# Stick-breaking attention's gate: SiLU from ScalarE's exponential and VectorE's reciprocal

## The chip, the cores and the metric

The kernel runs on one core of a Trainium2 chip. The metric is the device time of one execution in microseconds. TensorE, VectorE (DVE), ScalarE (ACT), GpSimd (POOL) and SyncE (SP, which here issues the DMAs of the weights) run beside one another, each through its own queue in order, and meet by semaphores.

## The reference, cut to what matters

The program computes two blocks on 256 tokens of width 1024: differential and MoBA attention with a mixture of experts, then a Mamba-2 mixer, a stick-breaking attention and two per-layer embeddings. The change lies in the stick-breaking attention of the second block:

```python
def stick_breaking_mixer(h, k, v, norm_g, w_in, q_g, w_out):
    qg = rmsnorm(h, norm_g) @ w_in
    gate = qg[..., SB_WIDTH:]
    ...
        log_keep = jnp.where(strict, jax.nn.log_sigmoid(-z), 0.0)
        suffix = lax.cumsum(log_keep, axis=3, reverse=True) - log_keep
        weights = jnp.where(strict, jnp.exp(jax.nn.log_sigmoid(z) + suffix), 0.0)
        outs.append(jnp.einsum('bhts,bhsd->bhtd', weights.astype(v.dtype), v[:, :, :kend]))
    ...
    return (o * jax.nn.silu(gate)) @ w_out
```

There are 16 heads of width 64. `rmsnorm` scales each token by one number, the token scale, which the kernel applies after the product with the weights: the gate in front of SiLU is the product's value g times the token scale r.

## The kernel before

Tokens lie in two tiles of 128 on the partitions (`t` = 0, 1). Products with large weights are made in three matmuls each, of a high and a low part of both operands: ScalarE copies a weight unit (4 x 128 rows by 512 columns) to its high part (`hi`, line 639), VectorE subtracts to get the low part (`lo`, line 1076), and TensorE multiplies. The order of all this work is written out by hand, per engine.

In the stick-breaking stage the sixteen heads run as a pipeline. Of head h:

- TensorE: `scores` (lines 2069 and 2071, 384 columns of transposed logits in one of four PSUM banks), `suffix` (lines 2078 and 2080, the running sum, added in the same bank), `outputs` (lines 2088 to 2090). In its loop it does `scores(h+2)`, a share of the gate product, `suffix(h)`, `outputs(h-2)`. `suffix(h)` waits for VectorE's softplus of head h.
- ScalarE: `exp(-|z|)` (line 944), the absolute value of head h+1 (line 924), the logarithm (line 948), then the exponential of the masked weights of head h-2 (line 938). After heads 1, 4, 8 and 12 (`SPLIT_AT`) it copies a weight unit's high part, after heads 2 and 11 (`SILU_AT`) it makes half of the gate.
- VectorE: `softplus(h)` (lines 1522 and 1525), `mask(h-1)` (line 1532), `take(h-3)` (line 1539: the head's output times its gate), then, one head after ScalarE's copy, the low part of the same weight unit, so at heads 2, 5, 9 and 13.

The gate product (`gate_part`, line 2054) fills banks 6 and 7 with 512 columns for each token tile. Its first half (heads 0 to 7) is done before head 3, its second half (heads 8 to 15) in shares of six matmuls in the turns of heads 4 to 11; its first matmul and the transposes that reuse the banks (line 1588) wait for `gate_ready`. ScalarE then takes SiLU of the two banks with the token scale as the activation's scale (line 930), and loads the table for exponential and logarithm again (line 932):

```python
for t in range(TT):
    act.activation(gate_b[:, t, 512 * c:512 * c + 512], banks[6 + t][:, :], ACT.Silu,
                   scale=rs[:, 4, t:t + 1]).then_inc(gate_ready, 1)
act.preload_act_table_set("natural_log_exp_and_others")
```

`rs[:, 4, :]` is the token scale of this stage, made by GpSimd (lines 997 to 999) from the sums `ss[:, 4, ...]`.

Of the kernel before, what the change touches and what calls it, by code (L numbers as in the profile page):

```python
# [22 lines left out]
ALU = mybir.AluOpType  # L23
ACT = mybir.ActivationFunctionType
# [5 lines left out]
TT = S // P  # L30
KT = D // P
HD = 64
# [105 lines left out]
def two_blocks(nc, d, out):  # L138
# [4 lines left out]
    with ctx:  # L143
        def sb(name, shape, dt=F32):
            return ctx.enter_context(nc.sbuf_tensor(name, shape, dt))

        def sem(name):
            return ctx.enter_context(nc.semaphore(name))
# [24 lines left out]
        headp = sb("headp", [P, 3, SSM_HEADS])  # L173
        nlam = sb("nlam", [P, 1])
        ss = sb("ss", [P, 6, 2, TT])
        rs = sb("rs", [P, 6, TT])
        wr = sb("wr", [P, KT, 36])
        wdt = sb("wdt", [P, KT, SSM_HEADS])
        counts_i = sb("counts_i", [P, 2], I32)
        banks = [ctx.enter_context(nc.psum_tensor(f"bank{i}", [P, 512], F32)) for i in range(8)]  # L180
# [37 lines left out]
        def cols(ap, n):  # L218
# [90 lines left out]
        gate_b = K(TT, D)  # L309
# [6 lines left out]
        o_b = hn  # L316
# [46 lines left out]
        zz_ps, ln_ready, sp_ready, suf_ps, we_ready, wm_ready, ob_ps, o_ready = map(sem, (  # L363
            "zz_ps", "ln_ready", "sp_ready", "suf_ps", "we_ready", "wm_ready", "ob_ps",
            "o_ready"))
        out_stored, gate_ready = sem("out_stored"), sem("gate_ready")
        rs_ready, hss_ready, hrs_ready, hssb_ready, hrsb_ready, rsd_ready, rsy_ready = map(sem, (
            "rs_ready", "hss_ready", "hrs_ready", "hssb_ready", "hrsb_ready", "rsd_ready", "rsy_ready"))

# [136 lines left out]
        SILU_AT = [2, 11]  # L506
# [99 lines left out]
        def _(act):  # L606
# [120 lines left out]
            for u in range(UNITS + 1):  # L727
# [7 lines left out]
                if 1 <= u <= DIFF_HEADS:  # L735
                    act.wait_ge(pv_ps, u)
                    for t in range(TT):

                        ins = act.activation(sq_a[:, t, 128 * (u - 1):128 * u], banks[5 + (u - 1) % 2][:, 128 * t:128 * t + 128],
                                             ACT.Square, accum_out=ssd[:, u - 1, t:t + 1])  # L740
# [56 lines left out]
            for ci, c in enumerate(XBC_ORDER):  # L797
                act.wait_ge(used_b, 2 * ci + 2)
                for k in range(4):
# [4 lines left out]
                                         scale=ccol[:, 24 * 3 + tile:24 * 3 + tile + 1])  # L804
# [40 lines left out]
            for k in range(8):  # L845
                c, g = k // 4, k % 4
# [3 lines left out]
                for b in range(2):  # L850
                    act.wait_ge(seg_ready, 2 * k + b + 1)
                    v = seg[:, k % 2, 512 * b:512 * b + 512]
# [52 lines left out]
            for n in range(4):  # L905
                half, t = n // 2, n % 2
# [16 lines left out]
                act.wait_ge(zz_ps, h + 1)  # L923
                mark(act.activation(absz[:, h % 2, :], banks[h % 4][:, 0:384], ACT.Abs))

            def gate_silu(c):

                act.wait_ge(used_b, AT_KV + 12 + 2 * c + 2)
                for t in range(TT):
                    act.activation(gate_b[:, t, 512 * c:512 * c + 512], banks[6 + t][:, :], ACT.Silu,  # L930
                                   scale=rs[:, 4, t:t + 1]).then_inc(gate_ready, 1)
                act.preload_act_table_set("natural_log_exp_and_others")

            absolute(0)

# [4 lines left out]
            for h in range(SB_HEADS):  # L940
                if h >= 2:
                    act.wait_ge(sp_ready, h - 1)
                act.wait_ge(act_step, chain[0])
                exped = mark(act.activation(expz[:, h % 2, :], absz[:, h % 2, :], ACT.Exp, scale=-1.0))
                if h + 1 < SB_HEADS:
                    absolute(h + 1)
                act.wait_ge(act_step, exped)
                act.activation(lnz[:, h % 2, :], expz[:, h % 2, :], ACT.Ln, bias=1.0).then_inc(ln_ready, 1)
                if h >= 2:
                    weights(h - 2)  # L950
                if h in SPLIT_AT:
                    hi(H_SOUT + SPLIT_AT.index(h))
                if h in SILU_AT:
                    gate_silu(SILU_AT.index(h))
                if h == 14:
                    turned_hi(6, (0,))
            weights(SB_HEADS - 2)
# [94 lines left out]
        def _(dve):  # L1052
            chain = [0]

            def link(ins):

                chain[0] += 1
                ins.then_inc(dve_step, 1)
                dve.wait_ge(dve_step, chain[0])
# [69 lines left out]
            for i in range(2):  # L1129
                link(dve.tensor_tensor(lamv[:, 2 * i, :], lamv[:, 2 * i, :], lamv[:, 2 * i + 1, :], ALU.mult))  # L1130
                ins = dve.tensor_reduce(lame[:, i:i + 1], lamv[:, 2 * i, :], AX.X, ALU.add)
# [372 lines left out]
            for n in range(4):  # L1504
# [2 lines left out]
                dve.wait_ge(hi_turned2, n + 1)  # L1507
                dve.tensor_tensor(hT2_lo[at], hT2[at], hT2_hi[at].bitcast(F32), ALU.subtract).then_inc(lo_turned2, 1)
            link(dve.memset(ga[:, 0:4], 1.0))
            link(dve.memset(mask3, 0.0))  # L1510
            for at in (0, 256):
                link(dve.tensor_copy(mask3[:, at:at + P], C("strictmask")))
# [14 lines left out]
            def mask(h):  # L1527

                dve.wait_ge(suf_ps, h + 1)
                if h >= 2:  # L1530
                    dve.wait_ge(ob_ps, h - 1)
                dve.tensor_tensor(wz[:, h % 2, :], banks[h % 4][:, 0:384], mask3, ALU.add).then_inc(wm_ready, 1)

            def take(h):

                dve.wait_ge(ob_ps, h + 1)
                dve.wait_ge(gate_ready, 2 if h < SB_HEADS // 2 else 4)
                for t in range(TT):
                    ins = dve.tensor_tensor(o_b[:, t, HD * h:HD * h + HD], banks[4 + h % 2][:, HD * t:HD * t + HD],
                                            gate_b[:, t, HD * h:HD * h + HD], ALU.mult)  # L1540
                ins.then_inc(o_ready, 1)

            for h in range(SB_HEADS):
                softplus(h)
                if h >= 1:
                    mask(h - 1)
                if h >= 3:
                    take(h - 3)
                if h - 1 in SPLIT_AT:
                    lo(H_SOUT + SPLIT_AT.index(h - 1))  # L1550
                if h == 13:
                    turn(6, ga, split=False, halves=(0,))
                if h == 15:
                    low(6, 0)
                    low(6, 1)
# [583 lines left out]
```

## Time and profile before

| | us |
|---|---|
| median of 3 runs | 845.46 |
| lowest, highest | 843.13, 845.96 |
| the profiled execution, its own time | 844.07 |
| its span in the trace | 842.3 |
| TensorE busy (share of the span) | 750.9 (89%) |
| VectorE busy | 425.3 (50%) |
| ScalarE busy | 341.8 (41%) |

The profile is one execution. Its page gives busy times and the chain that ended last: at each step back from the last instruction, to what released it. Shares are averages over stages with different limits. The views used below are the chain in order of time, the timeline of one engine (with the idle time ahead of an instruction and who ended it), groups of instructions by line and shape, and windows with the granted TensorE clock (1.00 is 2.4 GHz, 0.50 is 1.2 GHz). Names such as `arena` and `bank` stand for many tiles, so lines tell more than names.

### The profile page before, as it was taken

How to read it: one execution, taken by the hardware profiler on the slowest of the kernel's cores; microseconds unless marked ns; L12 is line 12 of the kernel's file. 1: busy time of each engine (PE TensorE's matmuls, PEld its weight loads, DVE VectorE, ACT ScalarE, POOL GpSimd, SP SyncE). 2: the span in 40 equal slices, each digit the busy share in tenths (PEclk: the TensorE clock that was granted, in tenths of full speed). 3: DMA queues.
4: the chain of work that ended last, by engine and by line, in shares of the span. 5: the costliest groups of instructions: out<-in, count | busy, mean ns of one | idle time of the engine just before them, and what ended most of it. 6: DMA issues, size and time to landing. Idle time of an engine off the chain costs nothing.

```text
span 842.3 us, 11761 instructions
## 1 busy us (share of the span) xinstructions
PE 750.9 (89%) x4746; PEld 576.0 (68%) x4746; DVE 425.3 (50%) x734; ACT 341.8 (41%) x517; POOL 100.9 (12%) x118
## 2 busy tenths in 40 slices
PE   3999889899986877859999999899998999898997
PEld 2888668656542433439998888567886887676785
DVE  4665654611111101167778555475659655555563
ACT  4654652110000000045656555624456454846351
POOL 0224000000000000010000564520000404000000
PEclk9999999999999988979999999979999999998799
DMA  9968519799999999972545223204654555211101
GB/s 347 378 206 299 200 70 423 306 374 421 403 420 421 421 419 421 393 276 101 199 164 193 96 101 101 73 27 169 226 167 140 198 189 165 96 51 51 41 10 51
DMA packets 59782, 185.48 MB, mean 220 GB/s; under 512 B 4688, under 2 KB 5456, under 8 KB 48336
## 3 DMA queue, kind: packets, MB, share of 16 engines
q1 hardware_dynamic: 59296, 183.62, 57.7%
q10 hardware_dynamic: 432, 1.10, 0.4%
q8 instruction: 38, 0.62, 0.3%
q14 instruction: 16, 0.13, 0.0%
HBM read 183.66 MB, written 1.05 MB: 219 GB/s over the span
## 4 chain that ended last, share of the span: by engine, by line
PE 70%; DMA 11%; DVE 9%; ACT 5%; issue 2%; POOL 2%; SPq 1%; ACTq 0%; DVEq 0%; POOLq 0%
PE bank L1610 11%; PE bank L1612 11%; PE bank L1611 11%; PE bank L1790 4%; DMA x_residual<-in_w_down 3%; DMA ring<-in_w_gate 3%; DMA arena<-in_w_down 3%; PE bank L1885 3%; PE bank L1886 3%; PE bank L1887 3%; PE bank L1764 3%; PE bank L1832 2%; PE bank L1801 2%; PE bank L2054 2%; DVE ring_r L1076 2%
## 5 line engine op out<-in xcount | busy, mean ns | idle before, releaser
L1076 DVE TENSOR_TENSOR ring_r<-ring,ring_r 128x2048 fp32r<-128x2048 f32 x72 | 165.0, 2310 | 47.9 <-ACT ring_r L639 47.8
L1610 PE MATMUL bank<-ring_r 128*128 128x512 f32 x352 | 140.6, 399 | 19.2 <-DVE ring_r L1076 14.4
L639 ACT ACTIVATE ring_r<-ring 128x2048 fp32r<-128x2048 f32 x72 | 136.8, 1914 | 37.0 <-PE bank L1612 32.8
L1612 PE MATMUL bank<-ring_r,hT_r 128*128 128x512 f32 x352 | 138.3, 393 | 0.0
L1611 PE MATMUL bank<-ring_r 128*128 128x512 f32 x352 | 138.0, 392 | 0.0
L1610 PEld LDWEIGHTS bank<-ring_r 128*128 128x128 f32 x352 | 66.8, 190 | 33.5 <-DVE ring_r L1076 14.4
L1612 PEld LDWEIGHTS bank<-ring_r,hT_r 128*128 128x128 f32 x352 | 66.7, 189 | 14.4
L1611 PEld LDWEIGHTS bank<-ring_r 128*128 128x128 f32 x352 | 66.9, 190 | 13.3
L1790 PE MATMUL bank<-ring,arena 128*32 128x256 f32 x640 | 65.2, 396 | 8.9 <-DMA ring<-in_w_gate 8.9
L1338 DVE TENSOR_TENSOR wr<-bank,wr 128x256 f32<-128x256 f32 x8 | 3.4, 425 | 131.0 <-ACT wr L762 131.0
L1790 PE MATMUL bank<-arena 128*32 128x256 f32 x384 | 53.5, 426 | 7.7 <-DMA arena<-in_w_gate 7.7
L997 POOL TENSOR_TENSOR rs<-ss 128x2 f32<-128x2 f32 x6 | 2.4, 407 | 455.9 <-ACT hn L630 455.9
L1885 PE MATMUL bank<-ring_r 128*128 128x256 f32 x192 | 54.8, 286 | 0.1
L1886 PE MATMUL bank<-hT_r,ring_r 128*128 128x256 f32 x192 | 54.5, 284 | 0.0
L1887 PE MATMUL bank<-ring_r 128*128 128x256 f32 x192 | 54.5, 284 | 0.0
L1790 PEld LDWEIGHTS bank<-ring,arena 128*32 128x32 f32 x640 | 31.9, 114 | 31.3 <-DMA ring<-in_w_gate 11.8
L760 ACT ACTIVATE arena<-bank 128x256 f32<-128x256 f32 x8 | 3.1, 384 | 90.7 <-PE bank L1810 90.7
L1610 PE MATMUL bank<-ring_r,arena_r 128*128 128x512 f32 x96 | 38.1, 397 | 0.0
L1612 PE MATMUL bank<-ring_r,arena_r 128*128 128x512 f32 x96 | 37.4, 390 | 0.0
L1611 PE MATMUL bank<-ring_r,arena_r 128*128 128x512 f32 x96 | 37.4, 389 | 0.0
L1416 DVE SCALAR_TENSOR_TENSOR arena<-bank,ccol,arena 128x255 f32<-128x255 f32 (+2 forms) x72 | 29.7, 475 | 15.1 <-ACT arena L801 14.7
L1885 PEld LDWEIGHTS bank<-ring_r 128*128 128x128 f32 x192 | 37.1, 193 | 0.3 <-issue 0.2
(280 smaller groups left out, 1339.4 us busy)
## 6 DMA issues: line engine op xcount, KB each, us to landing
ring<-in_w_up SPq DMA_DIRECT2D x28, 1024.0 KB, 24.1
arena<-in_w_gate SPq DMA_DIRECT2D x20, 1024.0 KB, 21.5
ring<-in_m_in SPq DMA_DIRECT2D x20, 1024.0 KB, 7.4
arena<-in_w_down SPq DMA_DIRECT2D x16, 1024.0 KB, 22.9
ring<-in_w_in SPq DMA_DIRECT2D x12, 1024.0 KB, 12.4
ring<-in_w_gate SPq DMA_DIRECT2D x12, 1024.0 KB, 15.4
ring<-in_m_out SPq DMA_DIRECT2D x8, 1024.0 KB, 5.1
ring<-in_ple_gate SPq DMA_DIRECT2D x8, 1024.0 KB, 5.1
```

Source lines behind the costliest of these rows:

```text
L639: act.activation(w_hi(h, of), ring[:, of.slot(of.split[h]), :], ACT.Copy).then_inc(w_hi_ready, 1)
L1076: dve.tensor_tensor(ring_r[:, slot, :], ring[:, slot, :], w_hi(h, of).bitcast(F32), ALU.subtract)\
L1416: ins = dve.scalar_tensor_tensor(v, src, w, v, ALU.mult, ALU.add)
L1610: pe.matmul(banks[bank0 + t][:, :], a, wh[:, k, :], start=kt == 0, stop=False)
L1611: pe.matmul(banks[bank0 + t][:, :], a, wl[:, k, :], start=False, stop=False)
L1612: ins = pe.matmul(banks[bank0 + t][:, :], b, wh[:, k, :], start=False, stop=kt == n_kt - 1)
L1764: ins = pe.matmul(banks[4 + b][:, P * k:P * k + P], hn[:, t, P * kt:P * kt + P], sel[:, q % 2, t, :], start=t == 0, stop=t == 1)
L1790: ins = pe.matmul(banks[6 + q % 2][SLOTS * e:SLOTS * e + SLOTS, HIDDEN * i:HIDDEN * i + HIDDEN], xg[:, kt, SLOTS * e:SLOTS * e + SLOTS], c ...
L1801: ins = pe.matmul(banks[2 * t + half][:, :], selwT_q[:, P * t:P * t + P], dn[:, 512 * half:512 * half + 512], start=False, stop=False, ski ...
L1885: pe.matmul(bank, wh, hT_hi[:, kt, :], start=kt == 0, stop=False)
L1886: pe.matmul(bank, wh, hT_lo[:, kt, :], start=False, stop=False)
L1887: ins = pe.matmul(bank, wl, hT_hi[:, kt, :], start=False, stop=kt == KT - 1)
```

## The change

SiLU(x) is x / (1 + exp(-x)). ScalarE now takes only exp(-r g) from the banks, with the negated token scale `nrs` as its scale, and loads no table for it by hand afterwards. VectorE adds one, takes the reciprocal in place and multiplies by g from the bank, in a new function `gate(c)`, called at heads 2 and 11 behind `mask` and ahead of `take` and `lo`. The token scale r, which is missing from that product, comes in where the head's output is multiplied by its gate, as the per-partition scalar of a scalar_tensor_tensor. `nrs` is made once by VectorE, behind a wait for the token scale, in the place of the unused sums. `gate_ready` is now raised by VectorE, and a new semaphore `gexp_ready` by ScalarE.

```diff
--- before.py
+++ after.py
@@ -173,6 +173,7 @@
         headp = sb("headp", [P, 3, SSM_HEADS])
         nlam = sb("nlam", [P, 1])
         ss = sb("ss", [P, 6, 2, TT])
+        nrs = ss[:, 4, 0, :]
         rs = sb("rs", [P, 6, TT])
         wr = sb("wr", [P, KT, 36])
         wdt = sb("wdt", [P, KT, SSM_HEADS])
@@ -363,7 +364,7 @@
         zz_ps, ln_ready, sp_ready, suf_ps, we_ready, wm_ready, ob_ps, o_ready = map(sem, (
             "zz_ps", "ln_ready", "sp_ready", "suf_ps", "we_ready", "wm_ready", "ob_ps",
             "o_ready"))
-        out_stored, gate_ready = sem("out_stored"), sem("gate_ready")
+        out_stored, gate_ready, gexp_ready = sem("out_stored"), sem("gate_ready"), sem("gexp_ready")
         rs_ready, hss_ready, hrs_ready, hssb_ready, hrsb_ready, rsd_ready, rsy_ready = map(sem, (
             "rs_ready", "hss_ready", "hrs_ready", "hssb_ready", "hrsb_ready", "rsd_ready", "rsy_ready"))
 
@@ -923,13 +924,12 @@
                 act.wait_ge(zz_ps, h + 1)
                 mark(act.activation(absz[:, h % 2, :], banks[h % 4][:, 0:384], ACT.Abs))
 
-            def gate_silu(c):
+            def gate_exp(c):
 
                 act.wait_ge(used_b, AT_KV + 12 + 2 * c + 2)
                 for t in range(TT):
-                    act.activation(gate_b[:, t, 512 * c:512 * c + 512], banks[6 + t][:, :], ACT.Silu,
-                                   scale=rs[:, 4, t:t + 1]).then_inc(gate_ready, 1)
-                act.preload_act_table_set("natural_log_exp_and_others")
+                    act.activation(gate_b[:, t, 512 * c:512 * c + 512], banks[6 + t][:, :], ACT.Exp,
+                                   scale=nrs[:, t:t + 1]).then_inc(gexp_ready, 1)
 
             absolute(0)
 
@@ -951,7 +951,7 @@
                 if h in SPLIT_AT:
                     hi(H_SOUT + SPLIT_AT.index(h))
                 if h in SILU_AT:
-                    gate_silu(SILU_AT.index(h))
+                    gate_exp(SILU_AT.index(h))
                 if h == 14:
                     turned_hi(6, (0,))
             weights(SB_HEADS - 2)
@@ -1507,6 +1507,8 @@
                 dve.wait_ge(hi_turned2, n + 1)
                 dve.tensor_tensor(hT2_lo[at], hT2[at], hT2_hi[at].bitcast(F32), ALU.subtract).then_inc(lo_turned2, 1)
             link(dve.memset(ga[:, 0:4], 1.0))
+            dve.wait_ge(rs_ready, 5)
+            link(dve.tensor_scalar(nrs, rs[:, 4, :], -1.0, None, ALU.mult))
             link(dve.memset(mask3, 0.0))
             for at in (0, 256):
                 link(dve.tensor_copy(mask3[:, at:at + P], C("strictmask")))
@@ -1536,14 +1538,26 @@
                 dve.wait_ge(ob_ps, h + 1)
                 dve.wait_ge(gate_ready, 2 if h < SB_HEADS // 2 else 4)
                 for t in range(TT):
-                    ins = dve.tensor_tensor(o_b[:, t, HD * h:HD * h + HD], banks[4 + h % 2][:, HD * t:HD * t + HD],
-                                            gate_b[:, t, HD * h:HD * h + HD], ALU.mult)
+                    ins = dve.scalar_tensor_tensor(o_b[:, t, HD * h:HD * h + HD], banks[4 + h % 2][:, HD * t:HD * t + HD],
+                                                   rs[:, 4, t:t + 1], gate_b[:, t, HD * h:HD * h + HD],
+                                                   ALU.mult, ALU.mult)
                 ins.then_inc(o_ready, 1)
+
+            def gate(c):
+
+                for t in range(TT):
+                    v = gate_b[:, t, 512 * c:512 * c + 512]
+                    dve.wait_ge(gexp_ready, 2 * c + t + 1)
+                    link(dve.tensor_scalar(v, v, 1.0, None, ALU.add))
+                    link(dve.reciprocal(v, v))
+                    dve.tensor_tensor(v, banks[6 + t][:, :], v, ALU.mult).then_inc(gate_ready, 1)
 
             for h in range(SB_HEADS):
                 softplus(h)
                 if h >= 1:
                     mask(h - 1)
+                if h in SILU_AT:
+                    gate(SILU_AT.index(h))
                 if h >= 3:
                     take(h - 3)
                 if h - 1 in SPLIT_AT:
```

## Rows read from the trace of the kernel before

**Rows 1.** The page, part 1: busy time, share of the span and instructions of each engine.

```profile
PE 750.9 (89%) x4746; PEld 576.0 (68%) x4746; DVE 425.3 (50%) x734; ACT 341.8 (41%) x517; POOL 100.9 (12%) x118
```

**Rows 2.** The chain, in order of time, around both gates (start us, us, what).

```profile
728.75 0.68 ACT arena L930
729.45 1.28 ACT L932
730.74 0.52 ACT arena L944
...
760.32 0.65 PE bank L2080 x2
...
764.23 0.65 PE bank L2080 x2
...
769.25 1.28 ACT L932
...
784.67 0.53 PE bank L2078 x2
```

**Rows 3.** Timeline of VectorE (start us, us, line, operation, tiles, shapes, idle before).

```profile
725.75 2.28 DVE L1076 TENSOR_TENSOR ring_r<-ring,ring_r 128x2048 fp32r<-128x2048 f32 x1
732.09 0.56 DVE L1522 SCALAR_TENSOR_TENSOR arena<-bank,arena 128x384 f32<-128x384 f32 x1 [4.05 <-ACT arena L948]
...
769.33 0.36 DVE L1539 TENSOR_TENSOR hn<-bank,arena 128x64 f32<-128x64 f32 x2 [3.17 <-ACT arena L930]
771.89 0.56 DVE L1522 SCALAR_TENSOR_TENSOR arena<-bank,arena 128x384 f32<-128x384 f32 x1 [2.20 <-ACT arena L948]
...
775.30 0.56 DVE L1522 SCALAR_TENSOR_TENSOR arena<-bank,arena 128x384 f32<-128x384 f32 x1 [1.66 <-ACT arena L948]
```

**Rows 4.** Timeline of TensorE, around both gates and at the last heads.

```profile
733.16 0.49 PE L2078 MATMUL bank<-arena,consts 128*128 128x128 f32 x2 [2.71 <-DVE arena L1525]
...
772.96 0.49 PE L2078 MATMUL bank<-arena,consts 128*128 128x128 f32 x2 [2.71 <-DVE arena L1525]
...
774.60 1.91 PE L1588 MATMUL bank<-consts,hn 128*128 128x128 f32 x8
...
781.42 0.80 PE L2078 MATMUL bank<-arena,consts 128*128 128x128 f32 x2 [0.15 <-DVE arena L1525]
...
788.93 0.43 PE L2088 MATMUL bank<-arena 128*128 128x64 f32 x2 [0.32 <-ACT arena L938]
```

**Rows 5.** Timeline of ScalarE, the two SiLU pairs.

```profile
728.16 1.27 ACT L930 ACTIVATE arena<-bank,rs 128x512 f32<-128x512 f32 x2 [3.00 <-PE bank L2054]
...
767.96 1.27 ACT L930 ACTIVATE arena<-bank,rs 128x512 f32<-128x512 f32 x2 [2.88 <-PE bank L2054]
```

**Rows 6.** VectorE's instructions by line and shape: busy us, mean ns, idle before.

```profile
L1453 DVE TENSOR_TENSOR arena<-bank,arena 128x512 f32<-128x512 f32 x8 | 5.5, 686 | 10.8 <-ACT arena L848 6.1 <-issue 4.8
...
L1539 DVE TENSOR_TENSOR hn<-bank,arena 128x64 f32<-128x64 f32 x32 | 5.6, 216 | 4.1 <-ACT arena L930 3.2 <-PE bank L2090 0.8
...
L1185 DVE RECIPROCAL arena<-arena 128x2 f32<-128x2 f32 x12 | 2.0, 163 | 0.7 <-ACT arena L723 0.6
...
L1396 DVE RECIPROCAL arena<-arena 128x64 f32<-128x64 f32 x1 | 0.6, 553 | 0.0
```

**Rows 7.** Line 1365 alone: duration in ns, lowest, median and highest.

```profile
L1365 DVE TENSOR_SCALAR arena<-arena x8: 474/480/1500, 551.4 to 565.6; 128x512 f32<-128x512 f32 x8
```

**Rows 8.** Windows: us, busy time of each engine, granted TensorE clock, DMA share, GB/s.

```profile
650.00:655.00 5.00, 5.00 (x24) 4.14 (x23) 4.74 (x9) 3.15 (x4) 0.00 (x0) 1.00 0.58 177
733.00:734.00 1.00, 0.84 (x3) 0.63 (x4) 1.00 (x5) 1.00 (x3) 0.00 (x0) 0.76 0.00 0
740.00:741.00 1.00, 1.00 (x6) 0.77 (x5) 0.00 (x0) 0.00 (x0) 0.00 (x0) 0.83 0.00 0
774.00:775.00 1.00, 1.00 (x9) 1.00 (x8) 0.00 (x0) 1.00 (x4) 0.00 (x0) 0.74 0.00 0
788.00:789.00 1.00, 0.68 (x6) 0.55 (x5) 0.93 (x5) 0.52 (x1) 0.00 (x0) 0.94 0.00 0
```

## What the change does to the time, predicted before it was run

> **What bounds the kernel now.** I read the shares of busy time first. TensorE is busy 89% of the span, VectorE 50%, ScalarE 41% [rows 1]. These are averages over stages, so they don't price an edit in one stage. The change touches one stage, the sixteen heads of the stick-breaking attention from about 716 to 790 us, so I went on to the chain of waits there, and then to the timelines of VectorE, TensorE and ScalarE around the two places where the gate is made.
>
> From head 4 to head 11 TensorE sets the pace: each head carries six matmuls of the second gate product, and the chain runs through TensorE alone, 3.91 us from one head to the next (760.32 to 764.23) [rows 2]. At the two gates it leaves TensorE. At the first it goes over the second SiLU (728.75), the table load of line 932 (729.45, 1.28 us), the exponential of head 3 (730.74), VectorE's softplus (732.09) and back to TensorE at 733.16, which had stood idle for 2.71 us [rows 2 to 4]. At the second gate it is the same: a load at 769.25 on the chain, and TensorE idle 2.71 us ahead of 772.96 [rows 2, 4]. The other two loads (those of the SiLU itself) lie in the waits of 3.00 and 2.88 us that ScalarE spends on the gate product anyway, so they are off the chain [rows 5].
>
> VectorE in those places: it subtracts a weight unit at 725.75 (2.28 us), is then idle 4.05 us, and starts softplus of head 3 at 732.09. At the second gate it waits 3.17 us for the SiLU, takes head 8 at 769.33, waits 2.20 us more and starts softplus of head 12 at 771.89 [rows 3]. What the reader is to see: each gate has a hole of only 4 to 5 us on VectorE, and its queue is in order.
>
> **What goes.** Two loads for SiLU, off the chain: nothing. Two loads of line 932, on the chain: 1.28 us each, 2.57 us at most. The SiLU over 128x512 becomes an exponential of the same shape with the same kind of scale; I take it at the same 0.68 us [rows 2].
>
> By the Trainium skill, page "ScalarE: Activation LUTs", section "What ACT_TABLE_LOAD costs", a switch costs 2.66 us with a drain, and its rules want functions grouped by table set. The trace shows 1.28 us and the next exponential starting 0.01 us behind it, so it does not show that drain here [rows 2]. By the page's figure the two loads on the chain would be an estimate of 5.3 us.
>
> **What comes on VectorE.** For each half of the gate and each token tile: an addition, a reciprocal and a product, the first two with a wait for their own end.
> - Addition of a constant, 128x512, SBUF to SBUF: the nearest row is L1365, median 0.48 us [rows 7].
> - Reciprocal, 128x512: not in the trace. There is 128x64 at 0.553 us and 128x2 at 0.163 us [rows 6]. The slope between them is 0.390/62 = 6.3 ns an element, and 0.553 + 448 x 0.0063 = 3.37 us. That is the value I take, as it uses the larger row and counts a fixed cost. Its upper bound is the larger row in proportion, 8 x 0.553 = 4.42 us. Its lower bound is a plain pass over 128x512, 0.69 us, by the product's row [rows 6]. The two reciprocal rows speak against that lower bound.
> - Product with a PSUM operand, 128x512: 0.69 us as in L1453 [rows 6].
> - The two waits on the engine's own end: 0.03 us each, an estimate: the exponential at 730.74 starts 0.01 us behind the load's end [rows 2], and a semaphore comes on top.
>
> A token tile costs 0.48 + 3.37 + 0.69 + 0.06 = 4.60 us, a gate 9.23 us with the step between the tiles.
>
> The head outputs change from tensor_tensor to scalar_tensor_tensor with one per-partition scalar, 32 times 0.216 us before [rows 6]. The form itself costs nothing: softplus is one over 384 columns and takes 0.56 us [rows 3], on the line between 0.216 for 64 and 0.686 for 512 columns of tensor_tensor [rows 6]. The scalar that is read per partition I bound by nothing and by a whole tiny instruction, 0.16 us. I take 0.05 us for the one pair that stands between the second gate and a softplus, and nothing elsewhere, as heads 4 to 11 are paced by TensorE. The negated scale is one tiny operation (0.16 to 0.22 us by the smallest rows [rows 6]) at about 651 us, where TensorE is busy 5.00 of 5.00 us and fed ahead [rows 8]: nothing on the path, and 0.2 us if that cover were gone. Its wait for the token scale I price at nothing too: the sums behind that scale come from squares that ScalarE makes ahead of copies which VectorE has already followed at this place in its queue.
>
> **The first gate.** The exponential of the first tile starts where SiLU started, 728.16 [rows 5], and VectorE hears of it 0.68 + 0.03 us later, at 728.87. Gate on VectorE: 728.87 + 9.23 = 738.10. What is queued behind it: first the weight subtraction that now runs at 725.75, in VectorE's hole, since in the code it stands behind the new gate call of head 2. It takes 2.28 us, and the hole that hid it is gone. So softplus of head 3 starts at 740.38, and not at 732.09: +8.3 us. What ScalarE does between 730.74 and that softplus (1.35 us) starts 1.28 us earlier, so its logarithm is ready at 730.8, and the saved load is wasted. TensorE waits for that softplus and resumes at 741.5 in place of 733.16 [rows 4]. The second gate product, which needs banks 6 and 7, waits for the gate, but the gate is done before softplus even starts, so it adds nothing. Heads 4 to 11 are bound by TensorE, so nothing of the 8.3 is won back.
>
> The clock: the granted clock fell to half in the window 733 to 734, just after the idle time, and came back in 740 to 741 [rows 8]. After a longer stop the work behind it is the same, so I take the same loss, with 2 us less or 2 more for where the return falls.
>
> **The second gate,** in times of before: the exponential of the first tile ends at 768.67, the gate at 777.90, then head 8 is taken (0.36 + 0.05), and softplus of head 12 starts at 778.31 in place of 771.89 [rows 3]: +6.4 us. TensorE's suffix product of head 12 moves by the same from 772.96 [rows 4]. Before, it then worked at full clock until the fall in 774 to 775 [rows 8]: suffix and outputs of that turn took 774.60 - 772.96 = 1.64 us [rows 4]. The same pair of steps at half clock took 784.67 - 781.42 = 3.25 us [rows 2, 4]. After 9 us of idle time I expect half clock from the start, 1.6 us more. From there to the suffix product at 781.42 TensorE was occupied but for 0.15 us [rows 4], so 1.45 us pass on. VectorE does not limit there: softplus of head 13 can follow behind one mask and one take, in place of the 3.4 us between 771.89 and 775.30 [rows 3]. From 781.42 on all moves alike, to the last outputs at 788.93 and the clock's return beside them [rows 4, 8]. This gate: 6.4 + 1.45 = 7.85 us.
>
> **The sum.** 8.3 + 7.85 = 16.15 us on the profiled execution's own 844.07 us (842.3 of span): 860.2 us. The median of the runs shown is 845.46, 1.4 above that execution, the lowest 843.13, so the same sum on the median would give 861.6. I stay at the profiled execution and let the range hold the other. A difference of 0.3%, 2.5 us, is about what can be told from no change.
>
> **Rivals.**
> 1. *The reciprocal in proportion to its length*, 4.42 us. Four of them add 4 x 1.05 = 4.2 us: 864.4. For it: the small row may hide a floor that any tiny operation pays (the sizes of 2 all take about 0.16), and then the slope is steeper. Against: a fixed cost exists in every other form. Chance 0.14. The Trainium skill, page "VectorE: DVE Perf Modes", walkthrough of the 8-slice pipeline, says the reciprocal is an iterative divide with a repeat count of 8. At the page's 0.96 GHz this is an estimate of 4.27 us for 512, so it sides with this rival; the 6.3 ns between this case's rows is under its 8.3.
> 2. *The reciprocal at the rate of any other pass*, 0.69 us. A gate is then 3.87 us. First: 728.87 + 3.87 + 2.28 = 735.02, +2.93. Second: 768.67 + 3.87 + 0.41 = 772.95, +1.06, and up to 1.45 for the clock: 848.1 to 849.5. Speaking against it are both reciprocal rows. Chance 0.02.
> 3. *TensorE's clock comes back elsewhere.* The low stretch behind the second gate lasted from 774 to 788 before [rows 8]. If it is broken off after some 5 us, the later suffix and output products run up to twice as fast, and by the pair of 3.25 against 1.64 us two such turns give back 3.2: 857.0. If it reaches into the output product, the same amount is lost: 863.4. Chance 0.20 for both together.
> 4. *The other side: faster.* The mechanism is the path 729.45 and 769.25: if VectorE's gate fits its hole, the loads go and 2.57 us with them, 841.5. The point from which it decides: softplus of head 3 could start at 730.8, and the gate starts at 728.87, so gate and weight subtraction together must be under 1.9 us, but the subtraction alone is 2.28. At the second gate the gate must be under 1.6 us, 0.8 a tile; the addition and the product alone are 1.17. So it can't be had by any row. Chance 0.01.
> 5. *The change doesn't take the loads away*, because the exponential fetches a table of its own. The exponential of line 938 follows a logarithm with no load between, so not likely; and the loads would lie under VectorE's 9 us: still 860.2. Chance 0.02, with the forecast's time.
>
> The forecast itself has 0.60; what is left, 0.01, is no change. Slower by over 0.3%: 0.98; within: 0.01; faster: 0.01.
>
> **The range.** Low end: rival 3's quick return and an addition and steps priced lower, 854. High end: rival 1 with the median's 1.4, 865.8, taken as 866.5 for the clock. Rival 2 stays outside.
>
> **What would show the steps.** Right: four reciprocals of 128x512 near 3.4 us, no table load between 718 and 830 us, softplus of head 3 some 8.3 us later, the weight subtraction directly behind the first gate, TensorE idle about 11 us ahead of the suffix product of head 3 and 9 us ahead of that of head 12, and heads 4 to 11 still at 3.9 us each. Wrong: a reciprocal near 4.3 or under 1 us; softplus of head 3 less late than gate and subtraction say; a head cadence that changes; a low-clock stretch of other length. The prediction would fall if VectorE's gate were off TensorE's path, that is if TensorE had other work in those gaps.

## The result and the profile after

| | before | changed |
|---|---|---|
| median, us | 845.21 (4 runs) | 857.09 (4 runs) |
| lowest to highest | 843.13 to 845.96 | 856.34 to 860.25 |
| the profiled execution, span in the trace | 842.3 | 854.5 |

The ratio is 1.0139, with a 95% interval of 1.0106 to 1.0173: 11.9 us slower. The forecast was 860.2 with a range of 854.0 to 866.5, so it lies on the right side, and 3.1 us too high. As a difference it is further off: +16.15 us were forecast, from the profiled execution's 844.07, and +11.9 were measured, from the median of 845.21. A second measurement of both kernels, below, gave 858.77 against 845.16, 13.6 us slower.

The page of the changed kernel, part 1, which answers to [rows 1]:

```profile
PE 748.5 (88%) x4746; PEld 574.2 (67%) x4746; DVE 444.5 (52%) x747; ACT 336.4 (39%) x513; POOL 100.8 (12%) x118
```

VectorE is busy 19.2 us longer (444.5 against 425.3), ScalarE 5.4 us less. Both are totals over the whole span, and neither is the 11.9 us.

VectorE's timeline around both gates answers to [rows 3]. Line 1551 is the addition, 1552 the reciprocal, 1553 the product, 1524 softplus, 1541 the taking of a head, 1076 the weight subtraction:

```profile
727.01 0.43 DVE L1551 TENSOR_SCALAR arena<-arena 128x512 f32<-128x512 f32 x1 [3.05 <-ACT arena L931]
727.47 3.35 DVE L1552 RECIPROCAL arena<-arena 128x512 f32<-128x512 f32 x1
730.86 0.69 DVE L1553 TENSOR_TENSOR arena<-bank,arena 128x512 f32<-128x512 f32 x1
731.47 0.42 DVE L1551 TENSOR_SCALAR arena<-arena 128x512 f32<-128x512 f32 x1
731.92 3.35 DVE L1552 RECIPROCAL arena<-arena 128x512 f32<-128x512 f32 x1
735.31 0.69 DVE L1553 TENSOR_TENSOR arena<-bank,arena 128x512 f32<-128x512 f32 x1
735.91 2.28 DVE L1076 TENSOR_TENSOR ring_r<-ring,ring_r 128x2048 fp32r<-128x2048 f32 x1
738.11 0.55 DVE L1524 SCALAR_TENSOR_TENSOR arena<-bank,arena 128x384 f32<-128x384 f32 x1
...
775.98 0.43 DVE L1551 TENSOR_SCALAR arena<-arena 128x512 f32<-128x512 f32 x1 [2.52 <-ACT arena L931]
...
785.07 0.47 DVE L1541 SCALAR_TENSOR_TENSOR hn<-bank,rs,arena 128x64 f32<-128x64 f32 x2
785.46 0.55 DVE L1524 SCALAR_TENSOR_TENSOR arena<-bank,arena 128x384 f32<-128x384 f32 x1
...
787.23 0.55 DVE L1524 SCALAR_TENSOR_TENSOR arena<-bank,arena 128x384 f32<-128x384 f32 x1
```

The reader is to see three things. The reciprocal over 128x512 takes 3.35 us. The weight subtraction, which ran in the hole before, stands at 735.91 directly behind the gate, and softplus of head 3 behind it at 738.11. And head 8's taking and softplus of head 12 follow the second gate without a pause.

TensorE's timeline, first gate (line 2085 ends the scores, 2092 starts a suffix product), then second gate and last outputs, answers to [rows 4]:

```profile
728.20 0.38 PE L2085 MATMUL bank<-arena 64*128 64x128 f32 x2
739.18 0.80 PE L2092 MATMUL bank<-arena,consts 128*128 128x128 f32 x2 [10.59 <-DVE arena L1527]
...
746.66 0.63 PE L2092 MATMUL bank<-arena,consts 128*128 128x128 f32 x2
```

```profile
786.52 0.80 PE L2092 MATMUL bank<-arena,consts 128*128 128x128 f32 x2 [8.97 <-DVE arena L1527]
...
801.33 0.43 PE L2102 MATMUL bank<-arena 128*128 128x64 f32 x2 [0.65 <-ACT arena L938]
```

The gaps of 2.71 us have become 10.59 and 8.97 us. ScalarE, at the first gate, has no load left, and the exponential of head 3 follows at once. This answers to [rows 5]:

```profile
726.29 1.26 ACT L931 ACTIVATE arena<-bank,ss 128x512 f32<-128x512 f32 x2 [4.30 <-PE bank L2068]
727.45 0.52 ACT L944 ACTIVATE arena<-arena 128x384 f32<-128x384 f32 x1
```

Windows of 1 us with the granted clock in the column before the DMA share and GB/s, at the four places where it changes. They answer to [rows 8]:

```profile
731.00:732.00 1.00, 0.00 (x0) 0.00 (x0) 0.97 (x3) 0.00 (x0) 0.00 (x0) 0.82 0.00 0
748.00:749.00 1.00, 1.00 (x6) 0.70 (x6) 0.00 (x0) 0.00 (x0) 0.00 (x0) 0.65 0.00 0
779.00:780.00 1.00, 0.00 (x0) 0.00 (x0) 0.96 (x2) 1.00 (x2) 0.00 (x0) 0.71 0.76 293
796.00:797.00 1.00, 1.00 (x6) 0.87 (x6) 0.66 (x2) 0.48 (x2) 0.00 (x0) 0.75 0.00 0
```

Weighed by these windows, the clock was at half from 731.6 to 748.7 and from 779.4 to 796.5. Much of that falls into the idle time, where it costs nothing. Behind the gaps 9.5 us (from 739.18) and 10.0 us (from 786.52) were run at half clock.

**Where the 12.2 us of span are.** The stage is compared from the start of the gate's first exponential or SiLU:

| stretch | before | changed | difference | forecast |
|---|---|---|---|---|
| all ahead of the gate | 728.16 | 726.29 | -1.87 | 0 |
| gate's start to softplus of head 3 | 3.93 | 11.82 | +7.89 | +8.3 |
| from there to the second gate's start | 35.87 | 37.15 | +1.28 | 0 |
| second gate's start to suffix product of head 12 | 5.00 | 11.26 | +6.26 | +6.4 |
| from there to the last outputs | 15.97 | 14.81 | -1.16 | +1.45 |
| the rest | 53.37 | 53.17 | -0.20 | 0 |

The stage itself is 14.3 us longer. The 1.87 us ahead of it arose early: the first weight subtraction behind the experts starts at 361.61 us against 363.49, and the two traces differ by the same 1.87 us when the stage begins. The change touches nothing ahead of 361 us. Over the profiled executions of all kernels here that part differed by up to 6 us, with softplus of head 0 at 717.4 to 723.4 us. So in the experiments I read the stage, from softplus of head 0 to the start of the last outputs, beside the time: 69.65 us before, 83.92 changed.

### The profile page after: what moved, and what is told of

Read it like the earlier page. It is cut to its first block, busy times and chain, and to the rows that moved or that the text cites. A ratio compares the mean times of both kernels' runs of the same rounds, so it can differ in the third digit from the quotient of the medians.

```text
span 854.5 us, 11771 instructions
## 1 busy us (share of the span) xinstructions
PE 748.5 (88%) x4746; PEld 574.2 (67%) x4746; DVE 444.5 (52%) x747; ACT 336.4 (39%) x513; POOL 100.8 (12%) x118
## 4 chain that ended last, share of the span: by engine, by line
PE 66%; DVE 13%; DMA 10%; ACT 5%; POOL 2%; issue 2%; SPq 1%; ACTq 0%; DVEq 0%; POOLq 0%
PE bank L1624 10%; PE bank L1626 10%; PE bank L1625 10%; PE bank L1804 4%; DMA x_residual<-in_w_down 3%; DMA ring<-in_w_gate 3%; DMA arena<-in_w_down 3%; PE bank L1899 3%; PE bank L1900 3%; PE bank L1901 3%; DVE ring_r L1076 3%; PE bank L1778 3%; PE bank L1846 2%; PE bank L1815 2%; PE bank L2068 2%
```

## The experiments

Two theories were open behind the result. One is the prediction's: VectorE's queue. Its rival: the half clock behind TensorE's gaps is what costs, so that what decides is whether there is a gap, not what fills VectorE. The tests first undo single parts of the change, then single parts of either theory. Two of the kernels leave something out and don't compute SiLU: "no reciprocal" leaves out the reciprocal, and "before, loads gone" takes an exponential for the gate and does nothing more to it. Their times price parts and can't be had by a correct kernel.

| kernel | time (median) | before beside it | ratio, 95% interval | stage |
|---|---|---|---|---|
| subtraction ahead of the gate | 856.89 | 844.52 | 1.0141, 1.0120 to 1.0162 | 82.41 |
| no reciprocal | 845.99 | 844.52 | 1.0030, 1.0010 to 1.0050 | 70.35 |
| before, loads gone | 835.72 | 844.52 | 0.9892, 0.9870 to 0.9914 | 61.07 |
| changed, long filler | 862.38 | 844.52 | 1.0215, 1.0189 to 1.0240 | 88.35 |
| before, SiLU one head later | 837.64 | 844.32 | 0.9928, 0.9900 to 0.9955 | 63.44 |
| Exp, Ln, Exp on ScalarE | 837.84 | 844.32 | 0.9932, 0.9906 to 0.9959 | 62.93 |
| changed, short filler | 851.34 | 844.32 | 1.0088, 1.0063 to 1.0114 | 78.04 |
| changed, gate one head later | 851.08 | 844.32 | 1.0086, 1.0058 to 1.0115 | 76.84 |
| changed, again | 858.77 | 845.16 | 1.0175, 1.0150 to 1.0199 | 83.96 |
| changed, loads kept | 858.14 | 845.16 | 1.0159, 1.0134 to 1.0184 | 83.90 |
| subtraction first, again | 857.90 | 845.16 | 1.0143, 1.0122 to 1.0164 | 82.34 |

**The reciprocal alone.**

```diff
-                    link(dve.reciprocal(v, v))
```

> The changed kernel with the reciprocals left out, so the gate is wrong by that factor; addition, product, order and waits stay. If the reciprocal is the term that costs, both gates are done 2 x 3.38 = 6.8 us earlier: TensorE's gap ahead of head 3's suffix product goes from 10.6 to about 3.8 us, that of head 12 from 9.0 to about 2.2 us, and the time to 857.1 - 13.5 = 843.6, with up to 2 us more where the half clock now lasts longer behind the second gate (13.4 us before against 10.2 since it resumed after). If the rest of the gate or the clock is what costs, less than half of the 13.5 us comes back, 850 or more.

TensorE's timeline at the first gate of that kernel:

```profile
733.98 0.80 PE L2091 MATMUL bank<-arena,consts 128*128 128x128 f32 x2 [3.82 <-DVE arena L1527]
```

The gap is 3.82 us, as expected. The stage fell by 83.92 - 70.35 = 13.57 us, four reciprocals of 3.35 us and their waits. The time fell less, from 857.09 to 845.99 (11.1 us), to 0.4 us above the 843.6 to 845.6 that were expected; the parts ahead of the stage differ between executions. So against the kernel before, the reciprocals are the loss, nearly whole. But without them and without the loads the stage is still 0.7 us longer than before. The remaining gap brought the clock down all the same, and head 3 to head 4's suffix product took 7.49 us, against 7.18 before.

**The loads alone.**

```diff
-                    act.activation(gate_b[:, t, ...], banks[6 + t][:, :], ACT.Silu,
+                    act.activation(gate_b[:, t, ...], banks[6 + t][:, :], ACT.Exp,
                                    scale=rs[:, 4, t:t + 1]).then_inc(gate_ready, 1)
-                act.preload_act_table_set("natural_log_exp_and_others")
```

> The kernel before, with Exp in the place of SiLU on ScalarE and no load behind it: nothing else is changed, VectorE has no new work, the gate's values are wrong. It prices the four table loads alone. By the chain of before two loads count, 1.28 us each: 845.2 - 2.6 = 842.6, with TensorE's two gaps 1.3 us shorter each (2.7 to 1.4). By the rival, that the gaps cost mainly by the half clock behind them, the gaps of 1.4 us no longer bring the clock down, and 3 us more come back at the first gate and some 4 at the second: 836 to 839. If loads lay off the path, 845.2.

TensorE's timeline at both gates of that kernel, and its windows:

```profile
732.20 0.49 PE L2077 MATMUL bank<-arena,consts 128*128 128x128 f32 x2 [1.28 <-DVE arena L1524]
...
767.38 0.49 PE L2077 MATMUL bank<-arena,consts 128*128 128x128 f32 x2 [1.28 <-DVE arena L1524]
```

```profile
732.00:736.00 4.00, 3.80 (x20) 3.07 (x21) 2.58 (x9) 4.00 (x7) 0.00 (x0) 1.00 0.28 108
736.00:744.00 8.00, 8.00 (x42) 6.46 (x41) 6.08 (x12) 4.07 (x11) 0.00 (x0) 1.00 0.01 2
767.00:768.00 1.00, 0.62 (x3) 0.52 (x4) 1.00 (x4) 1.00 (x1) 0.00 (x0) 0.98 1.04 408
768.00:771.00 3.00, 3.00 (x14) 2.60 (x13) 1.30 (x4) 2.51 (x6) 0.00 (x0) 0.50 0.08 30
771.00:772.00 1.00, 1.00 (x6) 0.79 (x5) 1.00 (x4) 0.00 (x0) 0.00 (x0) 0.81 0.00 0
```

Both gaps are 1.28 us long. At the first the clock didn't fall at all. At the second it was at half for 3.4 us, not 13.6. The stage is 8.6 us shorter for 2 x 1.28 us of loads on the chain. Gate's start to gate's start took 35.18 us in place of 39.80: 1.43 us less gap, and 3.2 us less between the suffix products of heads 3 and 4. Behind the second gap 2.56 us came back. The rival was right here, and the prediction's price for the loads, 2.57 us at most, was wrong by more than a factor of three. The time, 835.72, is 0.3 us under the 836 to 839 expected by the rival. This also prices the rest of VectorE's gate: the kernel without reciprocals has no loads either, and its stage is 70.35 - 61.07 = 9.3 us longer than this one. So the rest of the change, that is above all the addition, the product and the subtraction behind them, costs 9.3 us of stage, which is what the missing loads could have given, and the reciprocals 13.6 us more. The second gate also shows that the gap's length alone doesn't settle it: there the same 1.28 us were followed by half clock.

**The loads put back in the changed kernel,** with the changed kernel beside it on the same chip.

```diff
                                    scale=nrs[:, t:t + 1]).then_inc(gexp_ready, 1)
+                act.preload_act_table_set("silu_and_others")
+                act.preload_act_table_set("natural_log_exp_and_others")
```

> The changed kernel itself, beside the two below on one chip. Part of the span ahead of this stage differed by up to 6 us between the profiled executions of kernels that are alike there, so small edits want a partner from the same hour. 857, within 1.5.

> The changed kernel with two table loads put back on ScalarE behind each pair of exponentials, 2 x 1.28 us a gate. If the saved loads are wasted in the changed kernel, because VectorE needs 11.8 us from the exponential to softplus of head 3 and ScalarE under 3, softplus of heads 3 and 12 starts as late as without them and the time is that of its partner within 1 us. If they still counted, 2.6 to 5 us more.

ScalarE's timeline of it, first gate:

```profile
727.79 1.27 ACT L931 ACTIVATE arena<-bank,ss 128x512 f32<-128x512 f32 x2 [4.30 <-PE bank L2070]
729.08 1.28 ACT L933 ACT_TABLE_LOAD   x1
730.37 1.28 ACT L934 ACT_TABLE_LOAD   x1
731.66 0.52 ACT L946 ACTIVATE arena<-arena 128x384 f32<-128x384 f32 x1
```

With 2.57 us of loads the stage took 83.90 us, without them 83.96. The times (858.14 and 858.77) don't differ beyond their intervals; the changed kernel's own 858.77 is 0.3 us outside the 857 within 1.5 that was expected. So in the changed kernel the loads that it saves are worth nothing, which is what the prediction said of them. The 8.6 us above are there only as long as ScalarE is what TensorE waits for.

**The place of the weight subtraction.**

```diff
+                if h == 2:
+                    lo(H_SOUT)
                 if h in SILU_AT:
                     gate(SILU_AT.index(h))
...
-                if h - 1 in SPLIT_AT:
+                if h >= 3 and h - 1 in SPLIT_AT:
```

> The changed kernel with one line moved on VectorE: at head 2 the weight subtraction stands ahead of the gate and not behind it. If VectorE's queue in order is what TensorE waits for at the first gate, the subtraction falls back into the hole of 3.05 us ahead of the gate, softplus of head 3 starts right behind the gate's last product, 2.2 us earlier, and the time goes from 857.1 to about 854.9. If the subtraction were covered anyway (the rival: TensorE's half clock behind the gap decides, whatever the gap's length), the time stays within 0.5 us of 857.1.

> The changed kernel with the weight subtraction ahead of the first gate, again, beside the changed kernel. In the trace of its first run the stretch from the gate's start to head 3's softplus was 2.2 us shorter and that to the second gate 2.75, but the half clock behind the second gate lasted longer and took 1.2 back: 1.5 us less than its partner, if the clock returns as it did there; 2.7 if it returns as in the changed kernel.

VectorE's timeline of its first run:

```profile
729.79 2.28 DVE L1076 TENSOR_TENSOR ring_r<-ring,ring_r 128x2048 fp32r<-128x2048 f32 x1
732.92 0.43 DVE L1551 TENSOR_SCALAR arena<-arena 128x512 f32<-128x512 f32 x1 [0.85 <-ACT arena L931]
...
741.22 0.69 DVE L1553 TENSOR_TENSOR arena<-bank,arena 128x512 f32<-128x512 f32 x1
741.83 0.55 DVE L1524 SCALAR_TENSOR_TENSOR arena<-bank,arena 128x384 f32<-128x384 f32 x1
```

The subtraction lies in the hole, and softplus of head 3 follows on the gate: 9.63 us behind the gate's start (732.20 in this execution) in place of 11.82, the expected 2.2 us. To the second gate 2.75 us were saved. The end gave 1.2 us back, as the half clock behind the second gap lasted to 802.5, 12.8 us past the suffix product of head 12, against 10.0. The time missed: 856.89, where 854.9 was expected, and by the time alone this run fits the rival's 857.1. In the repetition the stage was 1.6 us shorter than its partner's, and the time 0.9 us (857.90 against 858.77), which the intervals don't separate. The mechanism is shown in the trace, a gain in the time is not.

**TensorE kept busy in the gaps.**

```diff
+                if h in (3, 12):
+                    if h == 12:
+                        pe.wait_ge(gate_ready, 3)
+                    for _ in range(28 if h == 3 else 9):
+                        pe.matmul(banks[5 if h == 3 else 6][:, 0:384], C("sufneg"), consts[:, 0:384],
+                                  start=True, stop=True)
                 suffix(h)
```

> The changed kernel with idle work on TensorE in both gaps: 28 matmuls of 384 columns into a free PSUM bank ahead of head 3's suffix product, and 9 into the first gate bank, once its product is taken, ahead of head 12's. Results are not touched. VectorE's gate stays as long. It tells how much of the loss is the clock: behind the gaps TensorE ran at half clock from 739.2 to 748.7 and from 786.5 to 796.7. If the filler keeps or brings back the full clock, 9.5 us of work shrink by up to 4.5 and 10.2 us by up to 4, less where VectorE or ScalarE then set the pace: 857.1 - (4 to 8) = 849 to 853. If the clock behind the gap does not count, or the filler does not hold it, the time stays at 857, or rises by what the filler overhangs the gap, up to 2 us.

```profile
734.45 18.33 PE L2120 MATMUL bank<-consts 128*128 128x384 f32 x56
752.62 0.39 PE L2092 MATMUL bank<-arena,consts 128*128 128x128 f32 x2
```

This missed, by my sizing: TensorE's timeline shows 18.3 us of filler (each matmul has two records) in a gap of some 11 us. The next run has `range(14 if h == 3 else 6)`.

> The changed kernel with idle work on TensorE in the gaps again, 14 and 6 matmuls in place of 28 and 9. One of them took 0.65 us at full clock, twice what I had reckoned, so the first run's filler ran 7.5 us over the first gap and 3 over the second, and its stage was 4.4 us longer. But behind the first gap the clock stayed at full, and from head 3's suffix product to the second gate it took 31.5 us against 36.1. With the filler inside the gaps that gain of 4.6 us should be left: 857.1 - 4.6 = 852.5, and up to 4 less if the full clock also comes back at the second gate. If the clock behind the gap is not what counts, 857.

```profile
729.10 9.30 PE L2120 MATMUL bank<-consts 128*128 128x384 f32 x28
739.76 0.49 PE L2092 MATMUL bank<-arena,consts 128*128 128x128 f32 x2 [1.37 <-DVE arena L1527]
...
743.78 0.38 PE L2092 MATMUL bank<-arena,consts 128*128 128x128 f32 x2
...
776.69 5.80 PE L2120 MATMUL bank<-consts 128*128 128x384 f32 x12 [3.02 <-DVE arena L1553]
```

With 9.3 us of filler in the gap the full clock held, head 3 to head 4's suffix product took 4.02 us in place of 7.48, and the second gate came 44.50 us behind the first in place of 48.97: 4.5 us, with VectorE's gate unchanged. At the second gap 1.4 us more came back; there the filler started 3.02 us late and the clock still fell, to half for 3.4 us from 776.7 and for 3.4 us again from 790.3. The time is 851.34, and the stage 5.9 us shorter. So of the 14.3 us that the stage lost, 5.9 came back with most of the half clock gone, and 8.4 stayed. This is not a clean division of the loss between queue and clock: the kernel before had half clock of its own, 6.8 us behind the first gap and 13.6 us behind the second, and no filler was tried in it.

**The order: one head later.** First in the kernel before, then in the changed one. Both have this edit, and nothing else:

```diff
-        SILU_AT = [2, 11]
+        SILU_AT = [3, 12]
...
-                if h >= 3:
+                if h >= 3 and h != 11:
+                    if h == 12:
+                        take(8)
                     take(h - 3)
```

> The kernel before with its SiLU and all four loads, only placed one head later on ScalarE (heads 3 and 12), and head 8 taken by VectorE one head later, behind softplus of head 12. It asks whether a gap on TensorE is needed at all. From the traces so far the gap costs mostly by the half clock behind it: with the loads gone and gaps of 1.3 us the stage from the gate's start to the last outputs took 52.2 us against 60.8. If that theory holds, softplus of heads 3 and 12 no longer waits for the gate, both gaps of 2.7 us close, the clock stays full at least at the first gate, and the time is about 833 to 836, although no load is taken away. By the rival, that it is the loads as such, it stays at 844 to 845, since the next head's logarithm then waits for them.

TensorE's timeline of the kernel before with this edit, where the first gap was (line 2073 ends the scores of head 5, 2080 starts the suffix product of head 3), and at the second gate (2090 starts the outputs of head 10):

```profile
730.63 0.38 PE L2073 MATMUL bank<-arena 64*128 64x128 f32 x2
730.94 0.49 PE L2080 MATMUL bank<-arena,consts 128*128 128x128 f32 x2
...
767.71 0.41 PE L2090 MATMUL bank<-arena 128*128 128x64 f32 x2 [1.79 <-DVE hn L1539]
```

The gap of 2.71 us is gone, and the clock stayed at full. All four loads are there, and the time is 837.64 against 844.32. It missed the expected 833 to 836 by 1.6 us: at the second gate TensorE still stood 1.79 us, ahead of the outputs of head 10, which wait for the taking of head 8, and the clock was at half for 13.7 us there.

> The changed kernel with the same instructions, only the gate placed one head later on both engines (heads 3 and 12) and head 8 taken behind it. The gate then stands behind softplus and mask of that head, and ahead of no weight subtraction. If the loss is the place in VectorE's queue, TensorE has the suffix and output products and the scores of one more head to do in the gap: head 4's suffix product about as late behind the gate's start as before (12 us against 20.4 in the changed kernel), the second gate 3 to 4.5 us later than before, and the time 847 to 851. If the 9 us of VectorE work cost the same wherever they stand, 857.

TensorE's timeline of the changed kernel with it (line 2070 starts head 4's share of the gate product, 2104 the outputs of head 10):

```profile
743.38 2.90 PE L2070 MATMUL bank<-ring_r,arena_r 128*128 128x512 f32 x6 [6.33 <-DVE arena L1553]
...
786.89 0.66 PE L2104 MATMUL bank<-arena 128*128 128x64 f32 x2 [8.94 <-DVE hn L1541]
```

It took 851.08, at the upper end of the expected 847 to 851. Head 4's suffix product came 13.9 us behind the gate's start, a little over the 12 expected. The later place gave 6.0 us here and 6.7 us in the kernel before (844.32 to 837.64). So it is worth about the same in both, and it doesn't make VectorE's gate cheaper: at the later place the changed kernel is 13.4 us slower than the kernel before (851.08 against 837.64, and 76.84 against 63.44 in the stage), as much as at the earlier one. TensorE now waits 6.33 us for VectorE's last product, since head 4's share of the gate product reuses the banks, and 8.94 us for the taking of head 8.

**ScalarE in VectorE's place.** The change without addition and reciprocal, with the order above:

```diff
+                v = [gate_b[:, t, 512 * c:512 * c + 512] for t in range(TT)]
+                at = [mark(act.activation(v[t], banks[6 + t][:, :], ACT.Exp, scale=nrs[:, t:t + 1]))
+                      for t in range(TT)]
                 for t in range(TT):
-                    act.activation(gate_b[:, t, ...], banks[6 + t][:, :], ACT.Exp,
-                                   scale=nrs[:, t:t + 1]).then_inc(gexp_ready, 1)
+                    act.wait_ge(act_step, at[t])
+                    at[t] = mark(act.activation(v[t], v[t], ACT.Ln, bias=1.0))
+                for t in range(TT):
+                    act.wait_ge(act_step, at[t])
+                    act.activation(v[t], v[t], ACT.Exp, scale=-1.0).then_inc(gexp_ready, 1)
...
-                    link(dve.tensor_scalar(v, v, 1.0, None, ALU.add))
-                    link(dve.reciprocal(v, v))
```

> The change without VectorE's addition and reciprocal: ScalarE makes 1/(1+exp(-x)) as Exp, Ln with a bias of 1 and Exp again, all from the table it has, one head later as in the run on the order; VectorE keeps only the product with the bank and the token scale in the head's product. ScalarE's work for a gate is six activations of 128x512, about 3.7 us, against 1.27 + 1.28 + 1.28 us before. If VectorE's time and the gaps are what count, this is as fast as the run with SiLU one head later or up to 2 us faster, 832 to 836. If the 2.4 us more of ScalarE work come onto the path, 838 to 841.

ScalarE's timeline, first gate, and TensorE's at the second (the last part of head 12's suffix product starts at 763.66, the outputs of head 10 at 767.85):

```profile
727.28 1.27 ACT L931 ACTIVATE arena<-bank,ss 128x512 f32<-128x512 f32 x2 [0.72 <-PE bank L2074]
728.43 1.15 ACT L935 ACTIVATE arena<-arena 128x512 f32<-128x512 f32 x2
729.47 1.14 ACT L938 ACTIVATE arena<-arena 128x512 f32<-128x512 f32 x2
730.51 0.52 ACT L950 ACTIVATE arena<-arena 128x384 f32<-128x384 f32 x1
```

```profile
763.66 0.81 PE L2100 MATMUL bank<-arena,consts 128*128 128x384 f32 x2
767.85 0.66 PE L2108 MATMUL bank<-arena 128*128 128x64 f32 x2 [3.38 <-DVE hn L1547]
```

The six activations take 3.2 us from 727.28 to 730.51, where SiLU and the load behind it took 2.58 us before, with 1.28 us of the other load in the wait. The time is 837.84, between the two expected ranges (832 to 836, 838 to 841), and the same as with SiLU one head later: what its loads save, the gap of 3.38 us at the second gate spends, as the gate there is ready later. Both beat the kernel before by 0.7%, and the changed kernel by 2.0 to 2.4%, by the ratios to the kernel before. Which of the two is better can't be told here.

## Why the prediction came out right, point by point

- *Reciprocal, 3.37 us from two small rows.* Measured 3.35. Rivals 1 (in proportion, 4.42) and 2 (0.69) fall. The iterative divide that the Trainium skill, page "VectorE: DVE Perf Modes", walkthrough of the 8-slice pipeline, describes gave an estimate of 4.27 us at one repetition a cycle; the measured slope from 64 to 512 columns is (3.35 - 0.553)/448 = 6.2 ns, and the measurement decides.
- *A gate, 9.23 us.* Measured 8.90 from 727.01 to 735.91. The addition took 0.43 and not 0.48, and a product overlaps what follows it by 0.08.
- *Softplus of head 3, +8.3 us.* Measured +7.89, gate and subtraction in the order forecast. In the trace, moving the subtraction gave its 2.2 us back.
- *Heads 4 to 11 win nothing back.* Right. From head 5 on the suffix products follow at 3.91 us, and with the full clock held the 4.5 us gained behind the first gate arrive whole at the second.
- *Second gate, softplus of head 12, +6.4 us.* Measured +6.26 at the suffix product.
- *The clock.* This is the step that failed, in size at both gates and in sign at the second. At the first I took "the same loss" as before: it cost 1.28 us more, as all the work behind the long gap ran at half clock for 9.5 us. At the second I reckoned with 1.45 us more, and it was 1.16 less: the clock came back 10.0 us behind the suffix product of head 12, and before only 15 us behind it. The prediction had tied the return to the last outputs ("from 781.42 on all moves alike"), and it did not move with them. Up to the suffix product of head 14 the term went as forecast in kind, 9.50 us against 8.46 before, +1.04 where 1.45 was put; from there to the last outputs it took 5.31 us in place of 7.51, where nothing was put. Rival 3 named this, with 3.2 us; the whole stretch was 2.6 us shorter than forecast. The sum's 16.15 us against 14.3 in the stage are this term, 1.3 us, and 0.5 us of the gates.
- *What was luck.* The measured 857.09 is close to rival 3's 857.0 partly by chance: the span ahead of the stage was 1.9 us shorter, the first gate's clock cost 1.3 us more, and the median of before is 1.1 us above the execution from which the sum started. Of the 16.15 us forecast, 11.9 were measured, and the stage alone shows 14.3.
- *What the loads are worth.* "2.57 us at most" was wrong, though the forecast didn't need it, since they are covered in the changed kernel. Taken away alone they are worth 8.8 us: behind gaps of 2.71 us the clock was at half for 6.8 and 13.6 us, behind gaps of 1.28 us for 0 and 3.4 us. Rival 4 was priced by the same mistake: had VectorE's gate fitted, the time would have been near 836, by the run without loads, not 841.5.
- *The scalar in the head's product* made a pair 0.47 us long in place of 0.36 [rows 3], 0.06 us an instruction in the bounds of 0 to 0.16, and the negated scale costs nothing that lasts: the trace is 0.2 us behind for three weight units and level again after them.
- *The span ahead of the stage* was taken as equal, and was 1.9 us shorter in the profiled execution. Why is open. It is not this change: the difference is there by 361.6 us, and kernels that are alike ahead of the stage spread over 6 us.

## What to carry to other kernels

Before moving work to an engine that is half idle, look at the hole in its queue at that very place: here 4 us for 9, with an unrelated subtraction queued behind it. Price a gap on TensorE with the half clock behind it, not with its own length; closing the first gap by placement alone (837.6) gave 6.7 us with every load still there. Compare a placement with the kernel before at the same placement: one head later made the changed kernel 6.0 us faster, and left it 13.4 us behind. Where a function can be built from others of the table that is loaded, compare all engines for its parts: Ln and Exp over 128x512 were under 0.6 us each on ScalarE, the reciprocal 3.35 us on VectorE.

## What the runs showed of the hardware that I had not expected

- Half clock went on long after a gap though TensorE was busy. In the kernel before, TensorE was busy 1.00 of 1.00 us in eleven of the twelve windows from 776 to 788, at a granted clock of 0.50. In the run with the shorter filler, the filler ran from 729.10 to 738.40 without a pause, and the clock was 1.00 from 728 to 771 us.
- The same gap of 1.28 us was followed by no half clock at the first gate and by 3.4 us of it at the second, in one execution.
- Two table loads in a row took 1.29 us each from start to start, and the next exponential began 0.01 us behind the second. The drain of 1.38 us, which the Trainium skill, page "ScalarE: Activation LUTs", section "What ACT_TABLE_LOAD costs", adds to a switch, is not shown here as time of ScalarE.
